# A hybrid GLA and sliding-window layer on eight cores: the gate projection in 96 columns, softmax weights divided before the transpose, one masked recurrent state per core

## The chip, the cores and the metric

The kernel runs on the eight cores of one Trainium2 chip. Every core runs the same program on its own data and no core talks to another. The metric is the device time in microseconds of the slowest core for one launch; the median of the kernel before is 747.42 us over three runs (746.48 to 747.54).

## What is computed

One layer of a streaming encoder, for a prompt of 512 frames and a sample of 32 new frames, width 1024, all in float32: a half-step SwiGLU (FFN 1), a token mixing with two branches, a second half-step SwiGLU (FFN 2) and a final norm. The change touches the token mixing alone. Cut to that:

```python
h = rmsnorm(x, norm_g)
gq, gk, gv, gr, glr, sq, sk, sv, gate_gla, gate_swa = in_projection(h, w_in)   # glr: 16 columns
logit = glr @ w_gate_up + b_gate                      # 16 -> 4 heads x 128
log_alpha = log_sigmoid(logit) / 16
# GLA: S_t = diag(alpha_t) S_{t-1} + k_t^T v_t,  o_t = q_t S_t      (4 heads, state 128 x 256)
# SWA: 16 query heads on 2 key heads of 64; window of whole chunks, with a sink per head
p = exp(s - m);  p = p / (sum(p) + exp(sink - m));  o_swa = p @ v
merged = sigmoid(gate_gla) * (o_gla_normed @ w_br_gla) + sigmoid(gate_swa) * (o_swa @ w_br_swa)
x = x + merged @ w_out
```

The outputs are the frames of prompt and sample, the recurrent states of both, and the newest 128 key and value rows of both.

## The kernel before, in words

**Who does what.** Each core owns 64 frames of the prompt; the 32 frames of the sample are done by core 0 (the others carry zeros there). So that the recurrence needs no exchange, a core works on up to 512 frames (T): its own 64 at the end, everything before them, and the 32 sample frames in a slot of their own. FFN 1, the keys (GK), the values (GV) and the gate's 16 columns (GLR) are done for all 512 frames, features on the partitions ("full" blocks, 24 matmuls of 128x512 each). All else is done for the 96 frames (NO) that the core owns or samples, frames on the partitions ("own" blocks, in parts of 6 matmuls).

**Exact products from a fast format.** A weight tile of 128x1024 ("unit") is loaded by SP into a slot `raw`. ScalarE (ACT) rounds it to fp32r (`wH`, line 884), POOL or DVE subtracts (`wL`, lines 585 and 1039), the activations are split in the same way, and PE runs three passes: high x high, high x low, low x high (`three`, line 599). Products in plain fp32 show as two matmul instructions each in the profile. Splits run three units ahead of PE; a slot of the parts is free again when PE is through with the unit four before.

**Order.** The order of the mixing stage is written out by hand in `mixing_order` (line 84): units, and between them small steps. Each engine walks the same list and does its own share of each step, strictly in this order, with semaphores between engines. A wait on one engine thus holds everything behind it on this engine. PE takes results from seven PSUM banks in turn, five for full blocks and steps, two for own blocks.

**The steps that matter here**, with their lines:
- GLR: a full block (line 699), each of whose eight slices waits for its own slice of the split activations (`s_h`); PE then sums the squares for the norm. DVE empties the block's 16 rows in line 1197. The 16x512 matrix of the gate is fetched by a DMA on ACT's queue (line 950).
- LG (line 754): one fp32 product with 16 rows for each head; SP (ACT, line 963), LA (DVE, a scan, line 1248), DE (ACT), KD (DVE), PT (PE) turn it into decayed keys.
- SV, VK: DVE empties SV in lines 1200 and 1201; ACT waits for that in step VK and issues six DMAs there (lines 958 to 962) before it splits more units.
- SC (scores and their maximum), EX (ACT, line 989, with the sum of the exponentials), PR (PE turns the probabilities, line 805; DVE copies them, lines 1301 and 1302), AV (probabilities stationary, values moving, four products of 64 columns, line 817; DVE divides by the denominator, lines 1305 to 1307, into `otok`), OT (PE turns `otok`, line 823; DVE copies it, lines 1310 to 1316, helper line 1030). This is done in six steps of 128 (head, frame) pairs.
- GP, GE, GX: exponents and factors of the block's own decay; GP is 14 small operations of DVE (lines 1325 to 1330), GX 17 (lines 1339 to 1345).
- PS (line 776): the state from the frames before the core's own, four products a head; DVE copies it (line 1280).
- OX (line 845): per head the output (`A` x values, own rows x own state, sample rows x sample state) and the growth of both states: five fp32 products of 256 columns; DVE updates two states (lines 1374, 1376).

**Loads.** SP loads units in order into four slots, which grow by two, three and two when AV5, LV3 and PS3 have been emptied (`FREED_BY`, line 258); SP waits in order for that.

## Time and profile before

| | |
|---|---|
| median of three runs | 747.42 us (746.48 to 747.54) |
| the profiled execution, its own time | 746.58 us |
| span of its slowest core (core 1) | 744.8 us; the eight cores: 737.4 to 744.8 |
| busy: PE, DVE, ACT, POOL | 703.3, 439.0, 260.1, 258.0 us |
| matmul instructions | 3013 |
| moved by DMA | 114.69 MB, mean 154 GB/s |
| chain that ended last | PE 68%, DVE 15%, DMA 9%, issue 3%, ACT 3%, POOL 1% |

FFN 1 runs to about 389 us of the span, the mixing stage to about 633, FFN 2 to the end. A row of the timeline has the start, the duration, the engine, the line, the operation with its operands and shape, and how many instructions it merges; in brackets stands the idle time before it and what ended it. Durations of neighbouring matmuls overlap; the price of one in a run of them is the distance of their starts. The chain of waits names what released each instruction, and a busy share says nothing of what an engine was waiting for elsewhere.

### The profile page before, as it was taken

The numbers are of one execution on the slowest core, as the hardware profiler recorded it, in microseconds if no ns is written. First come the engines' busy times: TensorE is split into PE (matmuls) and PEld (weight loads), VectorE is DVE, ScalarE is ACT, GpSimd is POOL, SyncE is SP. The second block draws the span as 40 slices with busy tenths as digits, with TensorE's granted clock in tenths as the row PEclk, the third lists the DMA queues.
The fourth block names the chain that finished last, engine by engine and source line by source line (L and its number), as shares of the span: only waits on it lengthen the run. The fifth ranks groups of instructions, "written<-read, shape, count | busy, mean of one in ns | idle before, by whom it ended". The sixth has DMA issues, their size and how long they took to land.

```text
span 744.8 us, 8050 instructions; the slowest of 8 cores (737.4 to 744.8 us)
## 1 busy us (share of the span) xinstructions
PE 703.3 (94%) x3013; PEld 522.5 (70%) x3013; DVE 439.0 (59%) x636; ACT 260.1 (35%) x323; POOL 258.0 (35%) x109
## 2 busy tenths in 40 slices
PE   3899999999999999999999889879999999899995
PEld 2688888888888888888887556657777645566563
DVE  5786645645645531111129579888854586687895
ACT  2622122122122131221222455333424343755664
POOL 2365444444444443444434555515434000000000
PEclk9999999999999999999999999979999999999998
DMA  8343332332332333233333634423547299999992
GB/s 252 122 142 114 97 100 86 96 101 87 90 103 87 91 89 98 86 94 92 105 110 83 204 113 145 147 76 114 186 144 264 70 320 320 339 315 340 330 328 80
DMA packets 33078, 114.69 MB, mean 154 GB/s; under 512 B 4352, under 2 KB 4960, under 8 KB 33040
## 3 DMA queue, kind: packets, MB, share of 16 engines
q1 hardware_dynamic: 31040, 111.05, 47.5%
q10 hardware_dynamic: 2000, 3.13, 1.3%
q8 instruction: 24, 0.39, 0.2%
q14 instruction: 14, 0.11, 0.1%
HBM read 112.56 MB, written 1.70 MB: 153 GB/s over the span
## 4 chain that ended last, share of the span: by engine, by line
PE 68%; DVE 15%; DMA 9%; issue 3%; ACT 3%; POOL 1%; SPq 0%; DVEq 0%; ACTq 0%
PE bank L591 67%; DMA raw<-f 8%; DVE wL L1039 2%; DVE gb L1254 1%; DVE small L1305 1%; ACT wH L884 1%; DVE hL L1046 1%; DMA xT<-x 1%; DVE sqsum L1052 1%; DVE kdec L1260 1%; POOL wL L585 1%; DVE hH L1045 1%; DVE small L1295 0%; PE bank L657 0%; DVE gv L1275 0%
## 5 line engine op out<-in xcount | busy, mean ns | idle before, releaser
L585 POOL TENSOR_TENSOR wL<-raw,wH 128x1024 fp32r<-128x1024 f32 (+1 forms) x105 | 257.8, 2460 | 314.4 <-ACT wH L884 314.4
L884 ACT ACTIVATE wH<-raw 128x1024 fp32r<-128x1024 f32 (+1 forms) x186 | 192.3, 1046 | 251.3 <-PE bank L591 187.2
L591 PE MATMUL bank<-hH,wH 128*128 128x512 f32 (+1 forms) x472 | 189.2, 401 | 13.8 <-DVE hL L1046 12.3
L591 PE MATMUL bank<-hL,wH 128*128 128x512 f32 (+1 forms) x472 | 187.1, 396 | 0.0
L591 PE MATMUL bank<-hH,wL 128*128 128x512 f32 (+1 forms) x472 | 182.8, 392 | 0.0
L1039 DVE TENSOR_TENSOR wL<-raw,wH 128x1024 fp32r<-128x1024 f32 x81 | 101.0, 1270 | 30.8 <-ACT wH L884 29.5
L591 PEld LDWEIGHTS bank<-hH,wH 128*128 128x128 f32 x472 | 90.3, 191 | 37.4 <-DVE hL L1046 13.0
L591 PEld LDWEIGHTS bank<-hL,wH 128*128 128x128 f32 x472 | 90.2, 191 | 21.3 <-issue 0.5
L591 PEld LDWEIGHTS bank<-hH,wL 128*128 128x128 f32 x472 | 88.9, 188 | 21.1
L591 PE MATMUL bank<-wH,hO 128*96 128x512 f32 x276 | 95.0, 426 | 2.0 <-DVE hO L1192 1.0
L1154 DVE TENSOR_TENSOR fp<-bank,rstd 128x512 f32<-128x512 f32 x22 | 15.2, 691 | 93.5 <-PE bank L591 93.4
L591 PE MATMUL bank<-hidH,wH 128*128 128x512 f32 x176 | 69.5, 395 | 0.0
L591 PE MATMUL bank<-hidL,wH 128*128 128x512 f32 x176 | 69.5, 395 | 0.0
L591 PE MATMUL bank<-hidH,wL 128*128 128x512 f32 x176 | 69.5, 395 | 0.0
L1164 DVE SCALAR_TENSOR_TENSOR xT<-bank,xT 128x512 f32<-128x512 f32 x8 | 5.5, 691 | 100.8 <-PE bank L591 100.8
L591 PEld LDWEIGHTS bank<-wH,hO 128*96 128x96 f32 x276 | 43.7, 165 | 28.2 <-issue 10.8
L1158 DVE TENSOR_TENSOR fp<-fs,fp 128x512 f32<-128x512 f32 x22 | 58.6, 2663 | 0.7
L591 PE MATMUL bank<-wL,hO 128*96 128x512 f32 x138 | 55.0, 398 | 0.0
L915 ACT ACTIVATE ft<-fg 128x512 f32<-128x512 f32 x22 | 13.9, 632 | 114.8 <-DVE fg L1151 114.8
L591 PEld LDWEIGHTS bank<-hidH,wH 128*128 128x128 f32 x176 | 33.0, 187 | 8.2
L591 PEld LDWEIGHTS bank<-hidL,wH 128*128 128x128 f32 x176 | 33.0, 187 | 8.0
L591 PEld LDWEIGHTS bank<-hidH,wL 128*128 128x128 f32 x176 | 33.0, 187 | 8.0
(234 smaller groups left out, 644.1 us busy)
## 6 DMA issues: line engine op xcount, KB each, us to landing
raw<-mix SPq DMA_DIRECT2D x75, 512.0 KB, 4.7
raw<-f SPq DMA_DIRECT2D x66, 512.0 KB, 12.6
raw<-f1i SPq DMA_DIRECT2D x44, 512.0 KB, 3.5
raw<-f1o SPq DMA_DIRECT2D x16, 448.0 KB, 3.3
raw<-f1o SPq DMA_DIRECT2D x8, 512.0 KB, 3.5
xT<-x SPq DMA_DIRECT2D x4, 512.0 KB, 10.2
tab<-table ACTq DMA_DIRECT2D x1, 626.5 KB, 9.6
state_s<-state ACTq DMA_DIRECT2D x1, 512.0 KB, 12.3
```

Of the source, the lines that this page charges most:

```text
L585: pool.tensor_tensor(low[:, 0:n], raw[RAW_SLOT[u][0]][:, 0:n], high[:, 0:n].bitcast(F32), ALU.subtract).then_inc(s_low_pool, 1)
L591: return pe.matmul(out, lhsT, rhs, start=start, stop=stop, skip_group_check=True)
L884: act.activation(wH[s][:, 0:n], raw[RAW_SLOT[u][0]][:, 0:n], ACT.Copy).then_inc(s_wH, 1)
L915: act.activation(ft[:, :], fg[:, :], ACT.Tanh, scale=0.5).then_inc(s_tanh, 1)
L1039: dve.tensor_tensor(part[:, 0:n], raw[RAW_SLOT[u][0]][:, 0:n], high[:, 0:n].bitcast(F32), ALU.subtract).then_inc(s_low_dve, 1)
L1045: link(dve.tensor_scalar(hH[:, k], xT[:, k], g, None, ALU.mult))
L1046: dve.scalar_tensor_tensor(out=hL[:, k], in0=xT[:, k], scalar=g, in1=hH[:, k].bitcast(F32), op0=ALU.mult, op1=ALU.subtract).then_inc(s_h, 1)
L1052: dve.tensor_tensor(sqsum[:, :], sqsum[:, :], sqs[:, k % 2, :], ALU.add).then_inc(s_acc, 1)
L1154: empty(dve.tensor_tensor(fp[:, :], out[:, :], rstd[:, :], ALU.mult), b)
L1158: link(dve.tensor_tensor(fp[:, :], fs[:, :], fp[:, :], ALU.mult))
L1254: link(dve.tensor_tensor_scan(gb[:, name % 2], tab[:, K_RST:K_RST + T], la[:, :], 0.0, ALU.mult, ALU.add))
L1260: dve.tensor_tensor(kdec[:, name % 2, 0:PRE], kdec[:, name % 2, 0:PRE], gk[:, name % 2, 0:PRE], ALU.mult).then_inc(s_kd, 1)
```

## The change

- **Gate unit.** One unit now holds the gate's 16 input columns for all slices and the 16x512 matrix, 640 columns in place of 1024. ACT and POOL write the input columns six times over into 96 columns (high, low, three times). PE runs two passes a slice (x high, x low) instead of three, and waits for the whole split input first. DVE makes of the 96 rows: high of the two sums, low, high; the matrix stands in matching rows (raw, raw, low), so that LG is one fp32r product of 96 rows. The tile of the matrix is zeroed once at the start.
- **Softmax.** A new step PN on DVE, in the list straight ahead of PR, divides the probabilities by their denominator. PR on PE waits for PN. AV holds the values stationary and moves the turned probabilities (two products of 256 columns), so that the result needs no turn; OT is gone and AV's two copies write the result.
- **State.** One state a core, loaded with the sample's state. On core 0 masks keep the sample's rows, on the others the own rows: PS multiplies the loaded state by a flag and adds; GX masks the row factors; KT masks the keys once; OX has one state product and one growth product. One state is stored.

The core of the diff (masks in the table, tiles placed elsewhere and the host's lists left out):

```diff
-    u("GV0", ("PR", 0), ("GT", 0), "GR0.0", ("EX", 1), ("AV", 0), ("LA", 3), ("PT", 2), ("SC", 2), "GR0.1", ("DE", 3),
-      ("PR", 1), ("EX", 2), "GR0.2", ("OT", 0), ("SC", 3), ("KD", 3))
-    u("GV1", ("VT", 0), ("AV", 1), ("PR", 2), "GR0.3", ("EX", 3), ("PT", 3), ("OT", 1), "GR1.0", ("AV", 2), ("GP", 0),
-      ("PR", 3), ("SC", 4), "GR1.1", ("GE", 0), ("OT", 2), ("EX", 4))
-    u("GV2", ("VT", 1), ("AV", 3), ("SC", 5), ("PR", 4), "GR1.2", ("GX", 0), ("OT", 3), ("EX", 5), ("PS", 0), "GR1.3",
-      ("AV", 4), "GB0.0", ("PR", 5))
-    u("GV3", ("VT", 2), ("OT", 4), ("DG", 0), ("KT", 0), "GB0.1", ("AV", 5), ("TH", 0), ("LV", 0), "GB0.2", ("OT", 5), ("LV", 1),
-      "GB0.3")
+    u("GV0", ("PN", 0), ("PR", 0), ("GT", 0), "GR0.0", ("EX", 1), ("AV", 0), ("LA", 3), ("PT", 2), ("SC", 2), "GR0.1", ("DE", 3),
+      ("PN", 1), ("PR", 1), ("EX", 2), "GR0.2", ("SC", 3), ("KD", 3))
+    u("GV1", ("VT", 0), ("AV", 1), ("PN", 2), ("PR", 2), "GR0.3", ("EX", 3), ("PT", 3), "GR1.0", ("AV", 2), ("GP", 0),
+      ("PN", 3), ("PR", 3), ("SC", 4), "GR1.1", ("GE", 0), ("EX", 4))
+    u("GV2", ("VT", 1), ("AV", 3), ("SC", 5), ("PN", 4), ("PR", 4), "GR1.2", ("GX", 0), ("EX", 5), ("PS", 0), "GR1.3",
+      ("AV", 4), "GB0.0", ("PN", 5), ("PR", 5))
+    u("GV3", ("VT", 2), ("DG", 0), ("KT", 0), "GB0.1", ("AV", 5), ("TH", 0), ("LV", 0), "GB0.2", ("LV", 1),
+      "GB0.3")
...
+                if u == U_MIX:
+                    gate = gate_columns(parts(u)[0], u)
+                    pool.wait_ge(s_wH, SPLIT_RANK[u])
+                    pool.tensor_tensor(gate[:, :, :, 1], gate_raw(u), gate[:, :, :, 0].bitcast(F32), ALU.subtract
+                                       ).then_inc(s_gate_low, 1)
+                    pool.wait_ge(s_gate_low, 1)
+                    pool.tensor_tensor(gup[:, :], gate_up_raw(u), gup[:, :].bitcast(F32), ALU.subtract
+                                       ).then_inc(s_low_pool, 1)
...
+                elif kind == "GLR":
+                    out = bank_free(b)
+                    u, rows = units[0], 3 * 2 * GRANK
+                    pe.wait_ge(*parted(u))
+                    pe.wait_ge(s_h, 2 * KD)
+                    for k in range(KD):
+                        gate = parts(u)[0][:, k * rows:(k + 1) * rows]
+                        mm(out[0:rows, :], gate, hH[:, k], start=(k == 0), stop=False)
+                        m = mm(out[0:rows, :], gate, hL[:, k], start=False, stop=(k == KD - 1))
+                    m.then_inc(s_unit, 1)
+                    norm(1)
...
-                    mm(bank_free(b)[:, :], gup[:, name * P:(name + 1) * P], glr[0:GRANK, :]).then_inc(s_att, 1)
+                    mm(bank_free(b)[:, :], gup[:, name * P:(name + 1) * P], glr[:, :]).then_inc(s_att, 1)
...
-                    pe.wait_ge(s_pr, name + 1)
+                    pe.wait_ge(s_pn, name + 1)
...
-                    for g in range(SKV):
-                        for i, n in enumerate((WIN, rest)):
-                            m = mm(out[:, g * SHD:(g + 1) * SHD], pts[0:n, name % 2, g, i, :],
-                                   v[i][0:n, g * SHD:(g + 1) * SHD], start=(i == 0), stop=(i == 1))
+                    turned = out[:, 0:SKV * P].rearrange("p (g q) -> p g q", g=SKV)
+                    for i, n in enumerate((WIN, rest)):
+                        m = mm(turned, v[i][0:n, :], pts[0:n, name % 2, :, i, :], start=(i == 0), stop=(i == 1))
...
-                    mm(out[0:NO, 0:GDV], qebo[:, name], state_o[:, name], start=False, stop=False)
-                    mm(out[0:NO, 0:GDV], qebs[:, name], state_s[:, name], start=False)
+                    mm(out[0:NO, 0:GDV], qeq[:, name], state[:, name], start=False)
                     out = bank_free(b + 1)
-                    mm(out[:, 0:GDV], kdTo[0:NO, name], v)
-                    mm(out[:, GDV:2 * GDV], kdTs[0:NO, name], v).then_inc(s_att, 1)
+                    mm(out[:, 0:GDV], kdTo[0:NO, name], v).then_inc(s_att, 1)
...
-                    act.dma_start(gup[:, :], gate_up).then_inc(s_mixin, 16)
...
+            dve.memset(gup[:, :].bitcast(F32), 0.0).then_inc(s_gate_zero, 1)
...
-                        dve.memset(qebo[:, :, OWN:NO], 0.0)
-                        dve.memset(qebs[:, :, 0:OWN], 0.0)
...
-                    empty(dve.tensor_tensor(glr[0:GRANK, :], out[0:GRANK, :], rstd[0:GRANK, :], ALU.mult), b)
+                    n = 3 * 2 * GRANK
+                    rows = slice(2 * GRANK, 2 * 2 * GRANK)
+                    link(dve.tensor_tensor(la2[1][0:n, :], out[0:n, :], rstd[0:n, :], ALU.mult))
+                    link(copy(glr[:, :], la2[1][0:n, :]))
+                    empty(dve.tensor_tensor(glr[rows, :], la2[1][rows, :], glr[rows, :].bitcast(F32), ALU.subtract), b)
...
+                elif kind == "PN":
+                    keys, _ = attention_shape(name)
+                    c = slice(2 * name, 2 * name + 2)
+                    dve.wait_ge(s_pr, name + 1)
+                    link(dve.tensor_tensor(rden, den[:, c], esum[:, c], ALU.add))
+                    link(dve.reciprocal(rden, rden))
+                    kept = probs[:, name % 2, :, 0:keys]
+                    dve.tensor_tensor(kept, kept, rden.unsqueeze(2).broadcast_to([P, SKV, keys]), ALU.mult
+                                      ).then_inc(s_pn, 1)
+                    dve.wait_ge(s_pn, name + 1)
...
                 elif kind == "AV":
-                    c = slice(2 * name, 2 * name + 2)
-                    link(dve.tensor_tensor(rden, den[:, c], esum[:, c], ALU.add))
-                    link(dve.reciprocal(rden, rden))
-                    empty(dve.tensor_tensor(otok[:, :].rearrange("p (g d) -> p g d", g=SKV),
-                                            out[:, 0:P].rearrange("p (g d) -> p g d", g=SKV),
-                                            rden.unsqueeze(2).broadcast_to([P, SKV, SHD]), ALU.mult), b)
...
-                    empty(copy(dst, out[:, 0:P].rearrange("p (j t) -> p j t", t=t)), b)
+                    turned = out[:, 0:SKV * P].rearrange("p (g j t) -> p g j t", g=SKV, t=t)
+                    copy(dst[0:SHD], turned[0:SHD, 0])
+                    empty(copy(dst[SHD:P], turned[SHD:P, 1]), b)
...
-                    dve.tensor_copy(eLo.unsqueeze(2), qeb[:, :, OWN - 1:OWN])
-                    dve.tensor_copy(eLs.unsqueeze(2), qeb[:, :, NO - 1:NO])
-                    dve.tensor_tensor(qebo[:, :, 0:OWN], qeb[:, :, 0:OWN], qg[:, :, 0:OWN], ALU.mult)
-                    dve.tensor_tensor(qebs[:, :, OWN:NO], qeb[:, :, OWN:NO], qg[:, :, OWN:NO], ALU.mult)
+                    link(dve.tensor_tensor(qeb[:, :, :], qeb[:, :, :], tab[:, K_ROWS:K_ROWS + NO].unsqueeze(1)
+                                           .broadcast_to([P, GH, NO]), ALU.mult))
+                    dve.tensor_tensor(eL.unsqueeze(2), qeb[:, :, OWN - 1:OWN], qeb[:, :, NO - 1:NO], ALU.add)
+                    dve.tensor_tensor(qeq[:, :, :], qeb[:, :, :], qg[:, :, :], ALU.mult)
...
                     m.then_inc(s_A, 1)
+                    dve.wait_ge(s_A, name + 1)
```

## Rows read from the trace of the kernel before

**Rows 1.** The page, part 1: busy time of each engine

```profile
PE 703.3 (94%) x3013; PEld 522.5 (70%) x3013; DVE 439.0 (59%) x636; ACT 260.1 (35%) x323; POOL 258.0 (35%) x109
```

**Rows 2.** PE's timeline in GV0 and GV2: the first and last probability turns (PR)

```profile
463.18 0.60 PE L805 MATMUL bank<-tab,probs 128*128 128x128 f32 x4
...
515.58 0.60 PE L805 MATMUL bank<-tab,probs 128*128 128x128 f32 x4
```

**Rows 3.** DVE's timeline, 467 to 523 us: copies of a turn (L1301), value blocks emptied (L1219), GP (L1325)

```profile
467.26 0.42 DVE L1301 COPY pts<-bank 128x256 f32<-128x256 f32 x1
...
475.96 0.42 DVE L1301 COPY pts<-bank 128x256 f32<-128x256 f32 x1
...
484.61 0.69 DVE L1219 TENSOR_TENSOR vtmp<-bank,rstd 128x512 f32<-128x512 f32 x1
...
495.15 0.29 DVE L1325 TENSOR_TENSOR lev<-bo 128x128 f32<-128x128 f32 x1
...
498.79 0.42 DVE L1301 COPY pts<-bank 128x256 f32<-128x256 f32 x1
...
504.52 0.69 DVE L1219 TENSOR_TENSOR vtmp<-bank,rstd 128x512 f32<-128x512 f32 x1 [2.22 <-PE bank L591]
...
521.65 0.42 DVE L1301 COPY pts<-bank 128x256 f32<-128x256 f32 x1
...
522.42 0.69 DVE L1219 TENSOR_TENSOR vtmp<-bank,rstd 128x512 f32<-128x512 f32 x1
```

**Rows 4.** Waits of the load queue, 480 to 640 us: what, for whom, us in total, times, longest

```profile
SPq L562 <- DVE state_o L1280: 6.9, 1, 6.9
```

**Rows 5.** Busy time by stretch, 600 to 633.5 us: engines, PEclk, DMA share, GB/s

```profile
600.00:633.50 33.50, 33.36 (x120) 17.61 (x120) 24.61 (x34) 12.11 (x12) 0.00 (x0) 1.00 1.01 329
```

**Rows 6.** PE's timeline: gate block's first and last pass, LG0, GK1

```profile
389.29 0.40 PE L591 MATMUL bank<-hH,wH 128*128 128x512 f32 x1
...
394.65 0.39 PE L591 MATMUL bank<-hH,wL 128*128 128x512 f32 x1
...
408.36 1.12 PE L591 MATMUL bank<-fs,gup 16*128 16x512 f32 x2
...
414.78 0.47 PE L591 MATMUL bank<-hH,wH 128*128 128x512 f32 x1 [0.95 <-POOL wL L585]
```

**Rows 7.** DVE's timeline: last FFN 1 split, gate block emptied (L1197), a copy in SBUF

```profile
390.81 0.75 DVE L1046 SCALAR_TENSOR_TENSOR hL<-xT,vec,hH 128x512 fp32r<-128x512 f32 x1
...
401.77 0.68 DVE L1197 TENSOR_TENSOR fs<-bank,rstd 16x512 f32<-16x512 f32 x1
...
403.48 2.37 DVE L1030 TENSOR_SCALAR kst_s<-kT 64x32 f32<-64x32 f32 x1
```

**Rows 8.** POOL's timeline beside it: two low halves, one after the other

```profile
400.79 5.02 POOL L585 TENSOR_TENSOR wL<-raw,wH 128x1024 fp32r<-128x1024 f32 x2 [6.38 <-ACT wH L884]
```

**Rows 9.** DVE's groups: the sum with the softmax denominators (L1305)

```profile
L1305 DVE TENSOR_TENSOR small<-small 128x2 f32<-128x2 f32 x6 | 8.2, 1360 | 3.9 <-PE bank L591 3.7
```

**Rows 10.** DVE's timeline, 517 us: a product of 128x384 in SBUF, an OT copy

```profile
517.12 0.54 DVE L1345 TENSOR_TENSOR kdo<-kdo,kg 128x384 f32<-128x384 f32 x1
517.59 0.28 DVE L1030 TENSOR_SCALAR osum<-bank 128x128 f32<-128x128 f32 x1
```

**Rows 11.** PE's timeline: AV3, and one product of OX0

```profile
504.80 1.42 PE L591 MATMUL bank<-vkeys,pts 128*128 128x64 f32 x8
...
538.80 0.60 PE L591 MATMUL bank<-state_o,qebo 128*96 128x256 f32 x2
```

**Rows 12.** PE's timeline: two long waits, with their releasers

```profile
442.89 0.55 PE L657 MATMUL bank<-tab,junk 96*128 96x96 f32 x4 [3.49 <-DVE junk L1030]
...
489.12 0.47 PE L823 MATMUL bank<-tab,otok 128*128 128x128 f32 x1 [2.81 <-DVE otok L1307]
```

**Rows 13.** Busy time by stretch, behind each of these waits: PEclk is third from the right

```profile
443.00:457.00 14.00, 14.00 (x54) 9.83 (x55) 11.35 (x15) 5.13 (x7) 8.45 (x3) 0.88 0.48 136
...
484.60:498.80 14.20, 10.31 (x33) 7.47 (x34) 11.14 (x34) 2.56 (x6) 2.34 (x1) 0.64 0.31 88
```

More of the change, by code:

```diff
@@ L327, in build @@
         ft = whole.place("ft", [P, T])
+        FS = whole.at
         fs = whole.place("fs", [P, T])
@@ L332, in build @@
         xt = whole.place("xt", [NO, D])
-        state_o = whole.place("state_o", [P, GH, GDV])
-        state_s = whole.place("state_s", [P, GH, GDV])
+        state = whole.place("state", [P, GH, GDV])
+        gup = whole.place("gup", [3 * 2 * GRANK, GH * GDK], F32R)
         small = whole.place("small", [P, 88])
@@ L337, in build @@
         alev = whole.place("alev", [P, NLV, NO // 2])
-        otok = whole.place("otok", [P, P])
         X, XSIZE = whole.at, KD * T * 4
@@ L365, in build @@
         vw = r.place("vw", [P, NWIN])
-        GUP = r.at
-        gup = r.place("gup", [GRANK, GH * GDK])
+        kdTo = r.place("kdTo", [P, GH, P])
         kst_o = r.place("kst_o", [P, SKV, KEYS_O])
@@ L432, in build @@
         win_mask = tab[:, K_WIN:K_WIN + KEYS_O]
-        eLo, eLs, ssq, sln, srs = (small[:, 4 * i:4 * i + 4] for i in range(5))
+        eL, ssq, sln, srs = (small[:, 4 * i:4 * i + 4] for i in range(4))
         nb = small[:, 20:24]
@@ L696, in _ @@
                     pass
+                elif kind == "GLR":
[9 more added lines that the diff above has]
+                    norm(1)
                 elif kind in FULL:
-                    full_block(b, units, hH, hL, ready=(s_h, KD) if kind == "GLR" else None)
-                    if kind == "GLR":
-                        norm(1)
+                    full_block(b, units, hH, hL)
                 elif kind in WINDOWED:
@@ L883, in split @@
                     act.wait_ge(s_unit, U_LAST_FULL + 1)
+                if u == U_MIX:
+                    act.activation(gate_columns(wH[s], u)[:, :, :, 0], gate_raw(u), ACT.Copy)
+                    rows = slice(2 * 2 * GRANK, 3 * 2 * GRANK)
+                    act.wait_ge(s_gate_zero, 1)
+                    act.activation(gup[rows, :], gate_up_raw(u)[rows], ACT.Copy).then_inc(s_wH, 1)
+                    return
                 act.activation(wH[s][:, 0:n], raw[RAW_SLOT[u][0]][:, 0:n], ACT.Copy).then_inc(s_wH, 1)
@@ L900, in _ @@
             act.dma_start(tab[:, :], table).then_inc(s_const, 16)
[L901 removed]
+            act.dma_start(state[:, :, :], state_in).then_inc(s_const, 16)
             for k in range(KD):
@@ L1279, in _ @@
                 elif kind == "PS":
-                    empty(dve.tensor_copy(state_o[:, name], out[:, 0:GDV]), b)
+                    empty(dve.scalar_tensor_tensor(out=state[:, name], in0=state[:, name],
+                                                   scalar=tab[:, K_FIRST:K_FIRST + 1], in1=out[:, 0:GDV],
+                                                   op0=ALU.mult, op1=ALU.add), b)
                 elif kind == "SC":
@@ L1427, in block_units, with mixing_units @@
     return list(tiles(w).reshape(P, -1, UC).transpose(1, 0, 2))
-def mixing_units(w_in, w_bgla, w_bswa, w_out):
+def mixing_units(w_in, w_bgla, w_bswa, w_out, gate_up):
     heads = w_bswa.reshape(SKV, SG, SHD, D).transpose(1, 0, 2, 3).reshape(SH * SHD, D)
     queries = w_in[:, C_SQ:C_SK].reshape(D, SKV, SG, SHD).transpose(0, 2, 1, 3).reshape(D, SH * SHD)
-    first = {"GK": C_GK, "GV": C_GV, "SK": C_SK, "SV": C_SV, "GL": C_GLR}
+    first = {"GK": C_GK, "GV": C_GV, "SK": C_SK, "SV": C_SV}
+    gate = np.zeros((P, UC), w_in.dtype)
+    gate[:, 0:KD * GRANK] = tiles(w_in[:, C_GLR:C_GLR + GRANK]).reshape(P, KD * GRANK)
+    gate[0:3 * 2 * GRANK, KD * GRANK:KD * GRANK + GH * GDK] = np.tile(gate_up, (3 * 2, 1))
     own = {"GQ": w_in[:, C_GQ:C_GK], "SQ": queries, "GR": w_in[:, C_GR:C_GLR], "GA": w_in[:, C_GA:C_GB],
@@ L1438, in mixing_units @@
         kind = name[:2]
-        if kind in first:
+        if kind == "GL":
+            units.append(gate)
+        elif kind in first:
             c = first[kind] + int(name[-1]) * P
@@ L1509 @@
     args = [nc.dram_tensor(n, maps[0][n].shape, mybir.dt.from_np(maps[0][n].dtype), kind="ExternalInput").ap()
-            for n in ("x", "f1i", "f1o", "mix", "f2", "table", "vectors", "gate_up", "state", "ck_t", "cv_t", "cv",
+            for n in ("x", "f1i", "f1o", "mix", "f2", "table", "vectors", "state", "ck_t", "cv_t", "cv",
                       "rows_gla", "rows_fin")]
```

76 lines of the change are left out of this document (40 added, 36 removed).

## The prediction

> **What bounds the kernel now.** I read the page first: PE is busy for 94% of the span [rows 1], so it looks as if every pass saved on PE were a gain. The timelines of PE and DVE over the token mixing say otherwise, and the change lies there. The turn of a step's probabilities (PR) starts on PE well before DVE copies its result: the first of six at 463.18 us and copied from 467.26, the last at 515.58 and copied from 521.65 [rows 2, 3]. DVE runs 4.1 to 6.1 us behind PE; from about 427 to 523 us PE fills the time that DVE is late with the next whole block, and DVE hardly pauses. So in this stretch a saved pass on PE is mostly worth a longer wait, and the reader has to look at what DVE gets to do and at when PE is allowed to go on. Behind it PE is bound to about 590. There the load queue is held until PS3 is emptied (6.9 us [rows 4]); from 600 on the DMA engines are full, share 1.01 [rows 5]. What is won or lost before PS3 moves everything behind it; what is won after it is lost to the transfers.
>
> **The front: the gate block.** It had 24 passes, one every (394.65 - 389.29) / 23 = 0.233 us [rows 6], and each waited for its own slice alone, so PE ran through while DVE still split the last slice. Now it has 16 passes and waits for all eight slices ahead of the first. The last split ends at 390.81 + 0.75 = 391.56 [rows 7]; with 16 x 0.233 = 3.7 the block ends at 395.3 in place of 394.9. The eight passes (1.9) are not won: +0.4, and the norm's sum behind it is as late. Then DVE empties the block with three operations where one took 0.68 [rows 7]; for the two new ones I take that price as well, +1.4. They stand ahead of SK, SV and VK on DVE, and SV's release lets ScalarE issue six DMAs before it may split GK1, whose low half on POOL PE waits for at 414.78 [rows 6]. So 1.8 us reach GK1. Two of the three operations work in SBUF alone, as a small copy does that took 2.37 us [rows 7] while POOL ran two low halves in 5.02 [rows 8]. That copy came just behind; I assume that the wait moves from it to the new ones (0), at most it is paid again (2.4). The front: +1.8, from 0.4 to 4.2.
>
> **The logits.** Two passes of together 1.12 [rows 6] become one of 0.40, the gate block's price [rows 6]: 4 x 0.7 = 2.9 of PE's time. I count 0, since PE's next step is each time a wait for DVE or POOL (0.95 before GK1, 3.49 before the second query turn [rows 6, 12]) and takes the gain. If PE were the bound it would be 2.9.
>
> **The attention steps (six).** New is PN on DVE, straight ahead of PR: sum, reciprocal, and a product over 128x384 in place. PR on PE waits for it, and DVE's next instruction is the copy of PR. Price on DVE: 0.54 for a product of this size [rows 10], and 0.3 for the other two, which AV had till now with a 128x128 product of about 0.3 and OT's copy of 0.28 [rows 10]. AV keeps two copies of together 0.5. So 1.4 in place of 0.9: +0.5 a step. Between PN and the copies DVE stands still while PE turns (0.60 [rows 2]): +0.6. Six steps: 6.6 us.
>
> Queued on PE behind the waiting PR are the parts of the query and gate blocks and the value blocks GV2 and GV3. PR3 waits for GP, which stands ahead of PN3 on DVE: 498.79 - 495.15 = 3.6 us [rows 3], and PN3's 0.9. PE now waits these 4.5 us. From its turn on it needs scores (0.6), a gate part (6 x 0.233 = 1.4) and GV2 (24 x 0.233 = 5.6): 7.7 from PR3's copies to GV2's emptying, which took 504.52 - 498.79 = 5.7 with a pause of 2.22 in it [rows 3]: +2.0. PR5 comes when DVE is through with GX, PS0 and AV4; GV3 stands behind it on PE. It was emptied 0.8 us after PR5's copies began, because PE had run it meanwhile [rows 3]; now it starts after the turn and is there after 5.6: +4.9. For GV1 it is 7.7 against 484.61 - 475.96 = 8.7 [rows 3]: 0. Together 6.9.
>
> Off this goes what AV is quicker by. Eight instructions took 1.42; four with 256 moving columns, of the kind that took 0.60 for two [rows 11], take about 1.1. OT's turn falls away. PE has no use for that here, but DVE waited 3.7 us for AV's results [rows 9]; I take 2.0 of it back, between 0 and 3.7.
>
> DVE's sum ahead of the reciprocal took 8.2 us for six, though the shortest possible is near 0.2 each [rows 9]; it meets POOL's low halves. It is there in the new order too, at other moments: 0 taken, back to -7.0 if POOL runs while DVE waits anyway. The wide product now reads two SBUF operands where it read PSUM; it stands behind the sum that has waited already, so I add nothing for it. The Trainium skill (GPSIMD Engine Reference, "1. Specifications") speaks against this part: VectorE and GpSimd share SBUF interfaces, and instructions with two SBUF inputs contend. By that rule the product can meet the next low half (2.5 us, half of [rows 8]); at two of six steps that would be +5.0 and a time of 765.5 in place of 760.5.
>
> **TensorE's clock.** Behind the wait of 3.49 us the granted clock was 0.88 over 14.0 us, behind that of 2.81 (and a shorter one) 0.64 over 14.2 [rows 12, 13]: spells at 1.2 in place of 2.4 GHz, a loss of 1.7 and 5.1 us of clock. The new order makes PE wait for 3 to 6 us ahead of PR0, PR1, PR3 and PR5, with a block that decides behind three of them. I take one mean spell more than now, 3.4; none would be 0, four 13.6.
>
> **Behind GV3** PE is the bound and its savings count: AV5 and the last OT with its wait, 0.9; and two of OX's five products a head, at half of the 1.12 for twice the columns less the drain, 0.45 each, for the three heads before PS3: 2.7. Sum -3.6.
>
> **Edits at nothing.** One state product in PS and one for two in OX, one mask product for two in KT, the wait on its own sum in LV, GX's masked products: DVE, a few tenths each way, under PE's blocks. The gate unit as two small operations on ScalarE and POOL runs a whole FFN block ahead of its use; uncovered it costs one low half, 2.5. The zeroed tile at the start lies under the first load. One load and one store less on ScalarE's queue: off the path.
>
> **The sum**: 1.8 + 6.6 + 6.9 - 2.0 + 3.4 - 3.6 = +13.1 on the profiled execution's own 746.58 (span 744.8), which is 0.84 under the median of the runs: 759.7, or 760.5 against the median. All low ends together give about 747, all high ends over 775.
>
> **Rivals.** (1) PE decides after all, and the result is faster: the gate's 1.9, the logits' 2.9, six AV and OT at 0.6 = 3.6, OX 3.6 = 12.0, or 735.4; half of it 741. It decides if DVE has PN done before PE comes to PR. For it speaks PE's 94%; against it that DVE was behind at the first and the last turn by 4.1 and 6.1 us. Chance 0.12. (2) The waits are paid with time that DVE lost to POOL: 7.0 of contention and the rest of AV's wait come back, and no spell at the low clock is added: 760.5 - 3.4 - 7.0 - 1.7 = 748.4, up to 753. For it speaks that DVE now stands still while POOL runs. 0.2, a quarter of it within the bound of no change. (3) The clock falls behind every long wait and PE crawls through GV1, GV2 and GV3: 13.6 in place of 3.4, 770.7. 0.16. The forecast itself, 754 to 766: 0.52.
>
> **The numbers.** 760.5 us. 0.2% (1.5 us) is about what a measurement tells from no change: faster 0.12, within it 0.05 (the quarter of (2)), slower 0.83. The range of 749 to 773 leaves out (1), the low end of (2) and the tail of (3).
>
> **What would show it.** Right: PE idle 4 us or more ahead of PR3 and 2 or more ahead of PR5, released by DVE's new product; GV2 and GV3 emptied at once when PE ends them, with DVE idle before; GV3's emptying 10 or more later than 522.42; PS3, and with it the full DMA phase, later by the whole difference; GK1 near 416.5. Wrong: PE's waits at PR under 1 us; GV3 emptied before 525; or a DVE without pauses through the attention steps.

## The result and the profile after

The changed kernel takes 775.49 us (median of 4 runs, 775.18 to 775.73) where the kernel before takes 746.95 (4 runs, 745.20 to 747.54): a ratio of 1.0391 [1.0378, 1.0404], or 28.5 us slower. 760.5 was forecast, with 749 to 773 as its range: the sign was right, the size was not, and the time lies outside the range.

The page of the profiled execution, part 1 (against [rows 1]):

```profile
span 773.7 us, 7933 instructions; the slowest of 8 cores (765.1 to 773.7 us)
...
PE 707.2 (91%) x2955; PEld 523.6 (68%) x2955; DVE 441.3 (57%) x637; ACT 260.2 (34%) x324; POOL 258.8 (33%) x110
```

PE issues 58 instructions fewer and yet is busy for 3.9 us longer. DVE, which gets more to do, is busy for 2.3 us longer only. Neither explains 28.9 us of span: the other 25.0 are idle time of PE. Its timeline has six waits at the line of the turn (L837), each ended by the new product of DVE (L1340):

```profile
478.16 1.12 PE L837 MATMUL bank<-tab,probs 128*128 128x128 f32 x4 [6.95 <-DVE probs L1340]
...
491.65 1.11 PE L837 MATMUL bank<-tab,probs 128*128 128x128 f32 x4 [5.01 <-DVE probs L1340]
...
506.93 0.80 PE L837 MATMUL bank<-tab,probs 128*128 128x128 f32 x4 [2.83 <-DVE probs L1340]
...
518.81 1.12 PE L837 MATMUL bank<-tab,probs 128*128 128x128 f32 x4 [5.37 <-DVE probs L1340]
...
534.58 1.11 PE L837 MATMUL bank<-tab,probs 128*128 128x128 f32 x4 [2.63 <-DVE probs L1340]
...
549.43 1.11 PE L837 MATMUL bank<-tab,probs 128*128 128x128 f32 x4 [5.12 <-DVE probs L1340]
```

Together they are 27.9 us. In [rows 2] the same instructions have no wait and take 0.60; here five of the six take 1.11, since they run at the lower clock. On DVE the mirror image stands: after each product it has nothing to do until PE has caught up (against [rows 3]).

```profile
502.60 0.69 DVE L1251 TENSOR_TENSOR vtmp<-bank,rstd 128x512 f32<-128x512 f32 x1 [2.90 <-PE bank L615]
...
529.64 0.69 DVE L1251 TENSOR_TENSOR vtmp<-bank,rstd 128x512 f32<-128x512 f32 x1 [6.02 <-PE bank L615]
...
558.38 0.69 DVE L1251 TENSOR_TENSOR vtmp<-bank,rstd 128x512 f32<-128x512 f32 x1 [6.98 <-PE bank L615]
```

GV1, GV2 and GV3 are emptied the moment PE ends them. The first and the last emptying (GV0 at 475.12, GV3 at 558.38) bound the stretch that has nearly all of the loss. Two views of it, before and after: busy time by stretch (PEclk is third from the right), and DVE's waits (us in total, times, longest).

```profile
466.31:522.42 56.11, 49.73 (x224) 37.26 (x224) 46.96 (x112) 19.30 (x36) 21.73 (x9) 0.91 0.36 107
...
DVE small L1305 <- PE bank L591: 3.7, 2, 2.6
DVE vtmp L1219 <- PE bank L591: 2.2, 1, 2.2
```

That was the kernel before (core 1); this is the changed one (core 6):

```profile
475.12:558.38 83.26, 59.25 (x211) 41.58 (x212) 49.48 (x121) 19.25 (x36) 22.51 (x9) 0.79 0.26 80
...
DVE vtmp L1251 <- PE bank L615: 15.9, 3, 7.0
DVE pts L1346 <- PE bank L837: 7.3, 6, 1.3
DVE osum L1059 <- PE bank L615: 4.6, 2, 3.4
```

Of the 27.2 us by which the stretch grew, DVE's busy time is 2.5 (49.48 - 46.96); the other 24.7 are time in which DVE does nothing. On PE the same 27.2 are 9.5 of busy time (59.25 - 49.73) and 17.6 of idle time. The engines take turns where they had run beside each other. Core 1 is among the slowest of the kernel before; its eight cores have 50.7 to 56.1 us here, those of the changed kernel 83.0 to 83.3. PE's longer busy time comes with a lower clock; 5 us slices behind two of the waits:

```profile
475.00:480.00 5.00, 1.84 (x9) 1.77 (x10) 3.58 (x9) 0.00 (x0) 2.29 (x1) 0.50 0.81 250
480.00:485.00 5.00, 5.00 (x17) 2.98 (x15) 1.51 (x5) 1.06 (x1) 1.30 (x1) 0.66 0.06 24
...
550.00:555.00 5.00, 5.00 (x14) 3.91 (x13) 0.74 (x2) 0.00 (x0) 0.00 (x0) 0.50 0.01 3
555.00:560.00 5.00, 5.00 (x32) 4.25 (x31) 1.59 (x5) 1.61 (x2) 0.49 (x1) 0.99 0.00 0
```

PE works through 480 to 485 and 550 to 555 without a pause and gets through 17 and 14 instructions, against 32 in the slice at 555. 0.50 is the 1.2 GHz level.

Where the span went, core 1 before against core 6 after: to the last split of FFN1 (390.81, now 395.26) +4.45, of which 1.9 is that core 6 began later (its first hidH, the high half of FFN1's hidden layer, at 41.63, that of core 1 at 39.72; cores differ so in every run), 1.4 the place of the tiles (below) and 1.1 a longer FFN1 on this core, for a reason that was not looked for; from there to the emptying of GK3 +4.4; to GV0 -0.1; GV0 to GV3 +27.2; to PS3 -2.6; from PS3 to the end -4.4. Sum +28.95. The load queue is held for PS3 as before and the DMA engines are full behind it (against [rows 4, 5]):

```profile
SPq L578 <- DVE state L1312: 7.0, 1, 7.0
```

```profile
640.00:670.00 30.00, 29.59 (x110) 15.91 (x109) 21.21 (x29) 15.42 (x19) 0.00 (x0) 1.00 1.00 334
```

### The profile page after: what moved, and what is told of

Its sections match the earlier page's. It is cut to its first block, busy times and chain, and to the rows that moved or that the text cites. A ratio compares the mean times of both kernels' runs of the same rounds, so it can differ in the third digit from the quotient of the medians.

```text
span 773.7 us, 7933 instructions; the slowest of 8 cores (765.1 to 773.7 us)
## 1 busy us (share of the span) xinstructions
PE 707.2 (91%) x2955; PEld 523.6 (68%) x2955; DVE 441.3 (57%) x637; ACT 260.2 (34%) x324; POOL 258.8 (33%) x110
## 4 chain that ended last, share of the span: by engine, by line
PE 70%; DVE 16%; DMA 7%; issue 3%; ACT 2%; POOL 0%; SPq 0%; DVEq 0%; ACTq 0%
PE bank L615 68%; DMA raw<-f 5%; DVE wL L1068 2%; DMA raw<-mix 1%; DMA xT<-x 1%; DVE gb L1286 1%; ACT wH L915 1%; PE bank L837 1%; DVE sqsum L1081 1%; DVE hH L1074 1%; DVE A L1405 1%; DVE hL L1075 1%; DVE small L1337 1%; DVE kdec L1292 1%; PE bank L681 0%
## 5 line engine op out<-in xcount | busy, mean ns | idle before, releaser
L615 PE MATMUL bank<-hH,wH 128*128 128x512 f32 (+2 forms) x472 | 193.6, 410 | 17.0 <-DVE hL L1075 14.5
L615 PE MATMUL bank<-hL,wH 128*128 128x512 f32 (+2 forms) x472 | 189.5, 402 | 0.0
L615 PEld LDWEIGHTS bank<-hH,wH 128*128 128x128 f32 (+1 forms) x472 | 92.0, 195 | 43.9 <-DVE hL L1075 15.1
L615 PEld LDWEIGHTS bank<-hL,wH 128*128 128x128 f32 (+1 forms) x472 | 91.9, 195 | 22.3 <-issue 1.1
L615 PE MATMUL bank<-wH,hO 128*96 128x512 f32 x276 | 97.3, 435 | 0.4 <-DVE wL L1068 0.2
L615 PEld LDWEIGHTS bank<-wH,hO 128*96 128x96 f32 x276 | 45.3, 170 | 24.6 <-issue 8.2
```

The lines of the kernel that those rows point to most:

```text
L615: return pe.matmul(out, lhsT, rhs, start=start, stop=stop, skip_group_check=True)
```

## The experiments

The edits are cut down to their core; lines that only say what is meant stand in place of the code where it is long.

The theory behind the first four: the softmax part makes nearly all of it, by waits ahead of the turn and the clock behind them. Rivals: the gate block's operations on DVE; POOL's contention with DVE; a cost spread over the whole kernel.

**The softmax alone.** The kernel before with PN, the turn behind it, the stationary values and the wait that step LV gets for its own sum; gate and state as they were.

```
+      PN: rden = 1 / (den + esum); probs *= rden    (DVE)
-      AV: 8 products, then otok = out * rden; OT: turn otok, copy
+      AV: 4 products with the values stationary, two copies
```

> The kernel before with the softmax part of the change alone (PN ahead of PR, values stationary, no OT). Theory 1, waits and clock: PE waits ahead of every PR for DVE's product and the clock falls behind these waits; this part carries nearly all of the loss, 766 to 773 us, and DVE's stretch from GV0 to GV3 grows from 56 to about 80 us. Rival, a sum of many parts: each of the three parts brings about a third, and this one gives 753 to 759. The prediction on record has 11.5 + 3.4 - 0.9 for this part, 761.

Measured: 771.93 against 745.63, 1.0349 [1.0329, 1.0369]. On core 1 the stretch from GV0 to GV3 is 82.7 us, and PE waits 26.7 us at the turn in it. So this one part is nearly the whole loss.

**The gate block alone.** One unit in two passes a slice with one wait ahead of it, three operations to empty it, one logit pass.

```
-  three passes for each slice, each slice waited for by itself
+  pe.wait_ge(s_h, 2 * KD)
+  for k in range(KD): two passes of 96 columns
```

> The kernel before with the gate unit of 96 columns and the one-pass logits alone. Theory 1: the wait for all slices and two more operations of DVE delay GK1 by 2 to 4 us, the logits' saved passes are hidden: 749 to 751 us. Rival, the delay is swallowed by the waits that follow: 746 to 747.5. Rival, the saved passes count: 742 to 745.

Measured: 750.76 against 745.63, 1.0067 [1.0049, 1.0084], so +5.0 where 1.8 was forecast. PE's timeline on core 3 shows where a part of it is, which the forecast had not:

```profile
393.64 0.71 PE L617 MATMUL bank<-hH,wH 128*96 128x512 f32 x1 [2.26 <-DVE hL L1085]
394.15 0.63 PE L617 MATMUL bank<-hL,wH 128*96 128x512 f32 x1
...
397.09 0.39 PE L617 MATMUL bank<-hH,wH 128*96 128x512 f32 x1
```

PE waits 2.26 us for the last split, and the eight passes behind it come every 0.43 us in place of 0.23. All eight cores of this execution wait 2.25 or 2.26 us there; on four of them (0, 3, 5, 7) the clock falls, on the other four it stays. On DVE the three operations that empty the block took much more than the 0.68 of [rows 7]:

```profile
405.60 0.69 DVE L1239 TENSOR_TENSOR fg<-bank,rstd 96x512 f32<-96x512 f32 x1
406.32 1.23 DVE L1069 TENSOR_SCALAR glr<-fg 96x512 fp32r<-96x512 f32 x1
407.58 2.77 DVE L1241 TENSOR_TENSOR glr<-fg,glr 32x512 fp32r<-32x512 f32 x1
...
411.41 0.17 DVE L1069 TENSOR_SCALAR kst_s<-kT 64x32 f32<-64x32 f32 x1
```

Where the 5.0 come from can be read from GK1, with its times taken from the start of the last split. GK1's first pass comes 1.9 us later than before on the four cores whose clock stayed (25.85 to 25.89, against 23.97 on core 1 before). On the four others it comes 3.6 to 4.2 later (27.60 to 28.20). And GK1's own clock falls behind its wait for POOL (1.9 to 2.8 us) on all cores but core 0: from its first pass to its emptying it takes 7.41 to 7.43 us in place of 5.85 to 5.88. On core 3, the slowest, that is 3.7 + 1.6 = 5.3.

**The masked state alone.** One state a core in place of two, PS, OX, KT and GX with it.

```
-  state_o, state_s; OX: 5 products a head, two updates
+  state = state * first + grown; OX: 3 products a head, one update
```

> The kernel before with the single masked state alone. Theory 1: PE is the bound behind GV3 and two of five products a head fall away ahead of PS3: 743 to 745 us. Rival, the savings lie under DVE or the transfers: 746.5 to 747.5.

Measured: 746.70 against 745.63, 1.0013 [0.9999, 1.0027]. PS3 comes earlier, measured from GV3, by about 1 us, and yet no time is won. What takes it back stands far from the edit: from the first hidH to the last split of hL (the low half of the normed activations), FFN1 takes 352.5 us where it took 390.81 - 39.72 = 351.1 (DVE's timeline, core 1, first and last row):

```profile
40.47 2.52 DVE L1025 TENSOR_SCALAR hidH<-fp 128x512 fp32r<-128x512 f32 x1
...
392.99 0.75 DVE L1041 SCALAR_TENSOR_TENSOR hL<-xT,vec,hH 128x512 fp32r<-128x512 f32 x1
```

The changed kernel has the same 352.5 (39.97 to 392.49 on its core 1): a pair of FFN1 blocks takes 11.25 us in place of 11.20, a pass 0.2343 in place of 0.2333. The part has no edit there; but the table is 384 bytes longer, and every tile behind it lies elsewhere.

**The whole change with its waits filled.** As changed, but PE runs idle passes into a bank that nothing reads at that time ahead of each turn (24, 16, 8, 18, 8 and 16 of them), so that it waits less and the clock stays up.

```
   PR, ahead of its wait for PN:
+  for _ in range((24, 16, 8, 18, 8, 16)[name]):
+      mm(norm_bank[0:NO, :], hO[:, 0, 0], hH[:, 0])
```

> The changed kernel with filler passes on PE ahead of the six waits at PR (24, 16, 8, 18, 8 and 16 passes, results never read; nothing else differs). Theory 1, half of the loss is the clock that falls behind the waits: with the waits filled the granted clock stays at full through GV1, GV2 and GV3, which take 5.6 us each again, and the time falls to 760 to 767 us although PE does more. Rival, the loss is the order of DVE and PE and the clock costs only what PE waits for anyway: 774 to 780.

Measured: 767.05 against 745.63, 1.0273 [1.0252, 1.0293], a little over the forecast band of the clock theory. The mean clock of the cores is 0.983 to 0.987 (0.962 to 0.973 without the passes). The stretch from GV0 to GV3 on core 2, as above:

```profile
475.42:549.61 74.19, 66.20 (x284) 46.18 (x283) 49.60 (x120) 19.15 (x36) 23.10 (x9) 0.95 0.29 88
...
DVE vtmp L1253 <- PE bank L615: 6.6, 2, 4.2
DVE pts L1348 <- PE bank L839: 5.3, 6, 1.2
DVE osum L1061 <- PE bank L615: 2.7, 2, 1.4
DVE smax L1326 <- PE bank L615: 1.6, 1, 1.6
DVE go L1061 <- PE bank L615: 0.6, 1, 0.6
```

83.3 became 74.2: 9.1 us go with the clock. A wait of 0.8 to 1.9 us is left ahead of each turn on all cores, so the idle passes do not hold it up. 18.1 us remain over the kernel before (56.1), with the clock up. GV3's own wait (6.09) lies at the edge and is not in these sums. The same two numbers by ratio: 1.0391 - 1.0273 = 1.2%, 8.8 us.

**Where the tiles lie.** Two runs. First the masked state again, with 128 bytes free behind the table, so that the tiles lie at the offsets within 512 bytes that they had before; then the kernel before, with 384 bytes free there and nothing else, which gives it the state's offsets.

```
   tab = whole.place("tab", [P, NK])
+  whole.place("pad", [P, 32])         (kernel before: [P, 96])
```

> The masked state alone, as before in this study, with 128 bytes left free behind the table, so that xT, hH, hL and hidH/hidL begin at the same offset within 512 bytes as in the kernel before. Theory 1 (the passes of FFN1 and of every full block are 0.4% longer because the tiles that they read begin at another offset): the stretch from the first hidH to the last split of hL falls from 352.5 us back to 351.1, a pass from 0.2343 to 0.2333 us, and the time from 746.7 to 743.5 to 745.2, so that the masked state is worth some 2 us. Theory 2 (the passes are longer for another reason, and the offset is chance): 352.5 us and 746 to 747.5 again.

> The kernel before with 384 bytes left free behind the table and nothing else, so that every tile behind it lies at the offset within 512 bytes that the masked state's longer table gives it. Theory 1 (the place of the tiles alone makes the passes 0.4% longer): the stretch from the first hidH to the last split of hL grows from 351.1 to 352.5 us, and the time by 2 to 4 us over the kernel before. Theory 2 (the offset matters only together with the other edits of the state): 351.1 us, and within 1 us of the kernel before.

Measured: the state with the free bytes 746.47 against 748.91, 0.9966 [0.9955, 0.9977], where it was 1.0013 without them. The kernel before, shifted: 749.72 against 748.33, 1.0022 [1.0007, 1.0037]. In DVE's timelines the stretch of FFN1 follows (state with free bytes, core 1; then before shifted, core 4):

```profile
40.24 2.51 DVE L1026 TENSOR_SCALAR hidH<-fp 128x512 fp32r<-128x512 f32 x1
...
391.33 0.76 DVE L1042 SCALAR_TENSOR_TENSOR hL<-xT,vec,hH 128x512 fp32r<-128x512 f32 x1
```

```profile
40.93 2.51 DVE L1031 TENSOR_SCALAR hidH<-fp 128x512 fp32r<-128x512 f32 x1
...
393.53 0.75 DVE L1047 SCALAR_TENSOR_TENSOR hL<-xT,vec,hH 128x512 fp32r<-128x512 f32 x1
```

351.1 and 352.6. The place of the tiles alone does it, in both directions: at the old offsets most cores have 351.1 and none less, at the new ones most have 352.5 and none less. Its cost is 1.4 us up to hL. In all it is 1.6 [0.5, 2.8] on the kernel before, under the 2 to 4 expected, while the two runs of the state differ by 0.5%, 3.5 us; what it costs behind FFN1 stays open. Which of the tiles it is, and which offsets are good, was not tried.

**The gate block with a wait for each slice.**

```
-  pe.wait_ge(s_h, 2 * KD)
   for k in range(KD):
+      pe.wait_ge(s_h, KD + k + 1)
```

> The gate block alone, with its one wait for all of hL (2.26 us of PE, and eight passes at half clock behind it) replaced by a wait for each slice inside the loop, as the kernel before has it. Theory 1 (TensorE's wait and its clock are the larger part of the 5.1 us): 747.5 to 749, and no row of GLR with an idle time over 1 us in front. Theory 2 (VectorE's three operations of 0.69, 1.23 and 2.77 us and GpSimd's two splits of 5.66 us decide, and TensorE waits behind LG0 and GK1 instead): 750 to 751 as measured with the one wait.

Measured: 750.96 against 748.91, 1.0037 [1.0022, 1.0051]. The kernel before was 3.3 us slower in this comparison than in the one that the expected times came from, so the ratios count: 1.0067 became 1.0037, 2.2 us of the 5.0, and theory 1 holds for nearly half. PE's 16 passes now run at 0.23 us with no wait in front (390.66 to 394.15 on core 1), though the norm's pass behind them waits 1.82 for DVE's squares. The remaining 2.8 us come through GK1, which waits for its low half from POOL, as it did before for 0.95 [rows 6]. SV is emptied 1.1 to 1.5 us later behind the last split than before, since DVE's new operations stand ahead of it, and GK1 starts 1.1 to 1.8 later; on cores 1, 2 and 7 its clock falls behind this wait too (7.41 us to its emptying in place of 5.87). Core 1:

```profile
417.95 0.47 PE L617 MATMUL bank<-hH,wH 128*128 128x512 f32 x1 [2.23 <-POOL wL L611]
```

**The whole change in another order.** Each PN stands earlier in the list and each PR later, so that one block of GR, GB or GV lies between them; AV follows a block behind.

```
-  GV0: PN0 PR0 GT0 GR0.0 EX1 AV0 LA3 PT2 SC2 GR0.1 DE3 PN1 PR1 ...
+  (GK3: ... PN0 KD2)
+  GV0: GT0 GR0.0 PR0 EX1 PN1 LA3 PT2 SC2 GR0.1 AV0 DE3 PR1 ...
```

> The whole change, with the division earlier on VectorE and the turn later on TensorE: one block of GR, GB or GV stands between each PN and its PR, and AV follows a block behind PR. Nothing is left out. Theory 1 (the loss behind the softmax is TensorE's waits ahead of the turn and the clock behind them): the six waits of 2.6 to 7.0 us fall below 1.5 each, GV0 to GV3 emptied from 83 us to 58 to 66, and the time to 750 to 760. Theory 2 (VectorE's 6.6 us of extra work and its contention with GpSimd set the pace, wherever the turn stands): GV0 to GV3 stays over 72 and the time over 764.

Measured: 755.07 against 748.91, 1.0082 [1.0057, 1.0106]. The change loses 29 us with its turns where it put them, and 6 with the same work in this order. GV0 to GV3 on core 3, the slowest, and PE's waits for the product from GK3 on:

```profile
478.78:536.18 57.40, 50.05 (x193) 34.75 (x193) 48.01 (x116) 17.77 (x34) 18.85 (x8) 0.85 0.32 101
```

```profile
PE bank L837 <- DVE probs L1340: 8.4, 4, 3.8
```

27.9 us of waits at the turn became 8.4, and DVE's busy time is what it was (48.01 against 49.48). Two of the waits, 2.9 and 3.8, are over the 1.5 expected. Some of the work now stands ahead of GV0: from GK3 to GV0 it is 18.5 us where it was 15.5, so from GK3 to GV3 98.8 (core 6 of the changed kernel) became 75.9.

**The same order without the gate block,** with the state and its 128 free bytes.

```
   the kernel before, with
+  the softmax part in the order above; state; whole.place("pad", [P, 32])
```

> The softmax part in that new order and the masked state with the 128 free bytes, the gate block as before. Theory 1 (gate 5 us, tile offset 2 us and the waits ahead of the turn are what the change loses): 5 to 8 us below the run above, 742 to 753, with the waits ahead of the turn below 1.5 us each; below 745 it beats the kernel before. Theory 2 (VectorE's added work decides): over 755, with GV0 to GV3 over 72.

Measured: 745.86 against 748.91, 0.9953 [0.9940, 0.9967]: 3.5 us under the kernel before. The state with its free bytes alone had 0.9966, so in this order the softmax part costs nothing and wins at most some tenths of a per cent. The stretch itself is not shorter for it: GK3 to GV3 takes 72.0 to 74.6 us on the eight cores, where the state alone with its free bytes has 66.0 to 73.7. Three waits at the turns stay over the 1.5 expected (next paragraph).

**The rest of the waits.** Turns and divisions moved once more, for three waits at the turn that were left (2.4, 1.6 and 3.8 us on nearly every core): GR0.1 too ahead of PR0, PN3 ahead of PT3, PN4 directly behind GV2's emptying. Once for the whole change, with the free bytes and the wait by slice, once without the gate block.

```
-  GV0: GT0 GR0.0 PR0 EX1 ...   GV1: ... EX3 PT3 PN3 GR1.0 ...   GV2: VT1 AV3 SC5 PN4 GR1.2 PR4 ...
+  GV0: GT0 GR0.0 GR0.1 PR0 EX1 ...   GV1: ... EX3 PN3 PT3 GR1.0 ...   GV2: PN4 VT1 AV3 SC5 GR1.2 PR4 ...
```

> The whole change with three repairs at once: 128 bytes left free behind the table, the gate block's wait taken slice by slice, and the division and the turn moved once more (GR0.1 also ahead of the first turn, PN3 ahead of PT3's copies, PN4 directly behind the emptying of GV2). Theory 1 (offset 2 to 3 us, the gate's wait 2 to 3 us, the three turns that still waited 1.6 to 3.8 us another 4 to 7 us): the waits ahead of all six turns fall below 1.5 us, and the time comes 8 to 12 us below the 755 of the first order, to within 4 us of the kernel before on either side. Theory 2 (what TensorE no longer waits for at the turns it waits for elsewhere, at PT or GV, since VectorE has no time left): 750 to 755, with new waits over 1.5 us on VectorE behind the turns.

> The softmax part in that second order and the masked state with the 128 free bytes; the gate block as before. Theory 1: the three waits that were left at the turns (2.4, 1.6 and 3.8 us) fall below 1.5 each, and the time another 3 to 7 us below the first order, a ratio of 0.986 to 0.992 to the kernel before. Theory 2 (VectorE has no time left): 0.994 to 0.997 as with the first order.

Measured: the whole change 749.53 against 748.33, 1.0003 [0.9991, 1.0015]: level with the kernel before, 0.8% (6 us, where 8 to 12 were expected) under the first order, and the free bytes (0.2 to 0.5%) and the wait by slice (0.3%) explain most of that. Without the gate block 748.60, 1.0009 [0.9980, 1.0038], 0.6% worse than the first order and outside what either theory said. The waits moved (without the gate block, core 2, GK3 to GV3, PE):

```profile
PE bank L805 <- DVE probs L1298: 5.8, 3, 4.4
PE bank L765 <- DVE kdec L1250: 2.0, 1, 2.0
PE bank L765 <- DVE vtmp L1211: 1.6, 1, 1.6
```

The 4.4 stands ahead of PR5, which did not wait in the first order. DVE is busy nearly without a break in this stretch (third pair of numbers; the first and the last of four slices):

```profile
453.00:473.60 20.60, 16.64 (x73) 11.17 (x73) 20.03 (x27) 11.56 (x21) 13.22 (x5) 1.00 0.50 145
...
503.60:526.00 22.40, 17.29 (x76) 11.84 (x74) 21.03 (x43) 10.83 (x20) 14.32 (x5) 0.98 0.32 95
```

94 to 97% of each of the four. That made a new theory, that VectorE's time is the bound of this stretch, and the last run was to test it.

**The division's product on ScalarE.** First order, state with free bytes; VectorE keeps the sum and the reciprocal.

```
-  dve.tensor_tensor(kept, kept, rden, ALU.mult).then_inc(s_pn, 1)
+  dve.reciprocal(...).then_inc(s_rd, 1)
+  act.activation(kept, kept, ACT.Copy, scale=1/sum)     (one for each group)
```

> The kernel of the softmax moved (first order) and the masked state padded, with the product of the division, 384 or 320 elements in 0.49 to 2.47 us on VectorE, taken by ScalarE instead (two activations with a scale for each step); VectorE keeps the sum and the reciprocal. Nothing is left out. Theory 1 (with the turns moved VectorE is the bound of the stretch from GK3 to GV3, 92 to 97 of 100 us busy, so that a wait taken from one turn comes back at another): taking 0.5 to 2.5 us a step from it brings the time 2 to 6 us below the 0.9953 of the first order, a ratio of 0.987 to 0.993. Theory 2 (the order of the steps decides, not VectorE's time): ScalarE waits for VectorE's reciprocal with its splits queued behind, and the ratio is 0.995 or over.

Measured: 745.48 against 749.49, 0.9954 [0.9937, 0.9970], the same as with the product on VectorE. Theory 1 falls: from GK3 to GV3 DVE is busy for 61.6 us in the mean of the eight cores in place of 67.1, and the stretch is only 1.3 us shorter (71.4 in place of 72.6), which the time does not show. VectorE did get air, 74% busy in the last stretch (core 4) where it had 92% on core 0 of the kernel with the product on it (19.94 of 21.60), and the time stayed. What was freed went into a new wait, for ScalarE's product. Two waits of PE over 1 us are left (core 4):

```profile
505.00:527.00 22.00, 18.39 (x70) 12.62 (x69) 16.35 (x38) 7.68 (x16) 9.65 (x5) 0.77 0.37 107
```

```profile
PE bank L806 <- ACT probs L993: 3.6, 1, 3.6
PE bank L592 <- DVE kdT L1270: 3.5, 1, 3.5
```

## Why the prediction was right in its mechanism and wrong in its size

**What held.** The forecast put the loss at the turn: PE would wait for PN ahead of PR3 by 4.5 us (5.37 measured) and ahead of PR5 by 2 or more (5.12), GV2 and GV3 would be emptied at once with DVE idle before, GV3's emptying would come 10 or more later (36), and PS3 with it. All of that is there, and the first rival, that PE decides and its saved passes count, is refuted: 58 instructions fewer, 28.5 us lost, and 23 of them back when only the order is changed.

**What failed, by terms.** The forecast was +13.1 on the profiled execution, the trace says +28.9. Two terms of the sum were far too small: TensorE's clock by 5.7 us in the softmax stretch and by up to 3.4 more in the gate block, where none was counted; the turns, blocks and AV by 6.6. (Two sums in the forecast are 0.1 too high: 0.6 + 1.4 + 5.6 is 7.6, and 5.6 - 0.8 is 4.8.)

- *TensorE's clock: "one mean spell more than now, 3.4".* This is the step that failed by most, with what the clock cost in the gate block (below). With the waits filled, GV0 to GV3 is 9.1 us shorter. All six turns have a wait, of 2.6 to 7.0 us, and behind most of them PE runs at 1.2 GHz. Rival 3 had the picture and the nearest time, 770.7, with a chance of 0.16, though its 13.6 for these spells is 4.5 too much: that part of the loss was elsewhere. The division into clock and waits is not exact: the kernel before has a spell of its own in this stretch (0.91 over it), the filled run 0.95.
- *Turns, blocks and AV: 6.6 + 6.9 - 2.0 = 11.5.* With the waits filled it is 18.1 (core 2 against core 1 before; against the shortest of the cores before, 50.7, it would be 23.5). Of the difference of 6.6, the turns are 1.7 (5.3 of DVE's waits in place of 3.6: 0.82 or more each and not 0.6), the value blocks 3.6 (6.6 and the 6.1 at the edge, less the 2.2 of before, is 10.5 in place of 6.9), AV 1.0 (2.7 us of waits for its results in place of 3.7, so 1.0 is won where 2.0 was taken), and GT and the scores 0.7, taken at 0 (2.2 of waits for them, while a wait of 1.5 for ScalarE fell away); DVE's busy time, +2.6, is 0.4 under the 3.0. GV2 and GV3 were priced about right (4.2 and 6.1 in the filled run, 4.2 and 4.9 by the forecast, the 2.2 of before in the first). GV1 was taken at 0, for 7.7 us of PE against 8.7 of DVE, and came 9.2 after PR1's copies (490.85 to 500.09 on DVE), 2.4 of them waited for. PR2 and PR4, at which no wait was forecast, wait 2.83 and 2.63.
- *Contention with POOL: 0.* Right on balance, and in part by luck of the order: the sum ahead of the reciprocal took 4.8 us in place of 8.2 [rows 9], and the wide product 0.49 to 0.56 each time, since none of the six ran beside POOL. The Trainium skill (GPSIMD Engine Reference, "1. Specifications") was set against this term: VectorE and GpSimd contend for the SBUF interfaces where an instruction of VectorE has two SBUF inputs. The traces agree: the small sum took 2.30 us beside POOL and 0.15 without it (changed kernel, core 6), and in the moved order without the gate block (core 4) the first product took 2.47 us beside three low halves on POOL (8.05 us from 462.18).

```profile
465.55 2.47 DVE L1298 TENSOR_TENSOR probs<-probs,small 128x384 f32<-128x384 f32 x1
```

- *The gate block: +1.8 (0.4 to 4.2).* 5.0 by the run that has it alone. The 1.8 itself is right: where the clock stays up, GK1 starts 1.9 later. DVE's two new operations were taken at 1.4 and are 4.0 (1.23 + 2.77, the latter with POOL at work beside it: two low halves, 5.66 us from 404.14), but 2.2 of that is the small copy's, which now takes 0.17 in place of 2.37, as assumed. What the forecast left out is the clock: 1.8 by the eight slow passes of the block on four cores, and 1.6 by slow passes of GK1 on seven. In the changed kernel GK1 starts at 421.51 on core 6, where about 416.5 was named; 4.45 of the 6.7 us over [rows 6] had come ahead of the last split, and 2.3 are the gate's. Its clock falls there too:

```profile
421.51 0.47 PE L615 MATMUL bank<-hH,wH 128*128 128x512 f32 x1 [2.34 <-POOL wL L609]
...
422.55 0.63 PE L615 MATMUL bank<-hH,wH 128*128 128x512 f32 x1
422.97 0.63 PE L615 MATMUL bank<-hL,wH 128*128 128x512 f32 x1
```

- *Behind GV3: -3.6.* -2.6 to PS3. The state alone, with its tiles in place, wins 0.34%, 2.5 us, where 2.7 was said for OX ahead of PS3, but that the two agree is luck: in the mean of the eight cores it wins 1.2 from GV3 to PS3 (67.0 in place of 68.2) and 2.2 behind PS3 (150.1 in place of 152.3), where the forecast had said that what is won is lost to the transfers. In the changed kernel, too, the part from PS3 to the end is shorter, 147.3 to 151.1 us on its eight cores where the kernel before has 150.7 to 154.7; the forecast carried PS3's delay through to the end. What sets this part was not tried.
- *Not in the sum at all: the place of the tiles,* 1.6 us, shown in both directions.

The parts measured alone come near the whole: 26.1 (softmax) + 5.0 (gate) - 2.5 (state) + 1.6 (tiles) = 30.2, against 29.2 (ratios, on 746.95). With the one run that has state and tiles together (+1.0) in place of the last two it is 32.1.

**Still open.** Whether an order exists in which PE never waits from GK3 to GV3. The first order, the second, and the first with the product on ScalarE left 10.3, 11.5 and 8.0 us of waits there (cores 0, 2 and 4), at other places each time; the kernel before has 2.4 to 7.0. That VectorE's time alone sets the pace was argued from its busy share; taking 5 us from it won no time, though a wait for ScalarE came in their place, so what bounds the stretch in a good order was not shown.

## What to carry to other kernels

A step that one engine did behind another engine's work, and now does in front of it, takes away the lead that the other engine had. Here that happened six times, and TensorE's clock fell behind most of the new waits. Read how far the one engine runs ahead of the other at that place before counting what the step itself costs, and count a price for the clock at each new wait. Put another block between the producer and the engine that waits for it; that alone gave back 23 of 29 us here, with the same instructions. Read the stretch that is edited and not the page's shares, and time one that is not edited as well: a longer table moved the tiles and cost 1.6 us where no line had changed. The Trainium skill (Perfetto Trace Analysis, "Optimization Strategy") says that the engine under most load can change over a kernel. The traces agree: from GK3 to GV3 in the second order DVE is busy for 69.7 of 72.9 us and PE for 61.4, where over the whole kernel before PE has 94% and DVE 59%. But the load alone did not say what a lighter DVE would win.

## What was not expected of the hardware

- The same passes take 0.2343 or 0.2333 us by where their tiles lie: 384 bytes ahead of them, with no other edit, made FFN1 1.4 us longer.
- Waits of the same length cost TensorE's clock on some cores and not on others. In one execution of the gate alone all eight cores waited 2.25 or 2.26 us at the same place; on four of them the eight passes behind ran at 1.2 GHz (one every 0.43 us), on the other four every pass but the first came 0.23 us behind the last. The price of such a wait is a range.
